# A new sequence of steps, and new banks, for the five engines of a hybrid decoder layer

## The diff under test

Only the strings of `ORDER` are replaced, all of them; the generators, the instructions, the DMAs and their sizes are the same. The table of before and the new one have the same letters in the same numbers. Of the 215 lines of the diff, these are the last strings of the mixer on TensorE, the last on GpSimd, and the first of the FFN on SyncE:

```diff
 ORDER = {
     "mixer": {
...
-            "1d0d1bbaabbM2abbabbM0abbabbM2abbabbM0abbabbM2abbabbM0abbabbM2abbabbM0abbabbM2abbabbM0abbabbM2abbabbM0abbabbM2abbabbM1bbbM0M2"
...
+            "e2baaeebe0e1bbe2bM0eeaae1M0bbaM2bbabM0babbabM1bbababM2babbabM0babbabM1bbababM2babbabM0bbababM1babbabM2bbababM0babbabM1babbbb"
...
-            "ggllllllmdohllollwwbbeMMMMMMMMMMMMMMbww"
...
+            "ldoollllhllbbllMllMMMeMMMMMMMMMMwwwwbww"
...
     "ffn": {
         "sp": (
-            "kkaaiiiiiiiiiifiiiiikaoaaaaaaaaooaooaooaooaaaaooaaooooooaaaaooaaooooooaaaaooaaooooooaaaaooaaooooooaaaaooaaooooooaaaafffffafooffooffooooggggggoogggooggooggooggoo"
...
+            "kkaafiiiiiiiiiiiiiiikaoaaaaaaaaffoofoofaoofoofafafffaaaaooooooaaooaaaaooooooaaooaaaaooooooaaooaaaaooooooaaooaaaaooooooaaooaaaaaoooooooogggggoogggooggooggoogggo"
```

More of the change, by code:

```diff
@@ new lines @@
+            "m1m0m2n1m0g2m1m0c2m1c0c1c2m0p1m0d2p0p1p0d1ddc1c2c0c1d2d2d2d0p2p0d2p1d0ddp0d2d1d2d1g2g1g2c0c1gg0c1gg0c1d2g0m0m2m0m2m1m0m2m1m0m2m1m0m2m1g0m2m1c0c2m1c0c1d2d2p0d2g2"
+            "g1g0p2p2d1gg1d2gd1d2g0p2c0c1c2c0ap1d2ag2p0n1m2m1m2m1m0m2m1m0m2m1m0n2m1m0m2c1c0c2bc1bam0g2bm0g2g1m0ap2d0g1bbd2d0bp0abgp0d2abg2p0p2gbp0p2p1g0e2abe0g2bm0m2m1m0m2m1"
+            "m0m2m1m0c2c1c0ac2bm1bm1m0m1p2p0m1n2g0p1c0c2bbc1c0m2bp1m2g0d2n0d2d1g0d1g0p1p2p0g1e2m1em1m0c1c0ec2m1m0m1c0m2m1m2g0m1p2p0m1g2p0c1c2c0c1p2m0m1g0m2m1g0p2p1gm2p1m2d2g"
@@ new lines @@
+            "2gd2e1e2g0d1p2p0p1n2p0c2c1c0c2aap1p1p0p1e2bn0p1eaep1p2g0e1m0m1m0m1m2m0m1m2c0m1c2bc1c0bm2m1g0m2g1m0m2e0p1ag2bg0m1e2bm1ec1egac2bc1bc2m1abbd1g2gd1d2abbe2e0d2g1abg1"
+            "e0m2m1em2m1m2em1m2p0p1n2m0p2m0m1p0bp1babm2p0m1g2ag1e2bbe2m1m2e0m1p2g1eam1ee2e1g0m2e1gd2bbd2ebeabd1g1gd1be2ae0bn1g2e0bg2ap1m2m1ec2c1ebm0c2c0m1am2m1m2p0m1p2m1bbc1"
+            "c0abbc1c0bm2m1m2p0p1bp2m0g1bm0m1g2m0p1e0m2c0c2c1ac0ag2d1e0d1d2g0e0g2d1m2m1m2em1m2em1g2p0p1n2p0m2m1p0p2bg1p0p2m1ap0p1bp2m0e1bm0g1e2ap0m1e2g0m1bbem1egbg1m2ge1m2e1"
@@ new lines @@
+            "g0am2e1g0d2bd2em0ed2m0e1e2am0e1m2m0ec2c0ebbc1c2n0abbm1m2g0e1m0e2g1am0e2bm1m0c1ec0ebc2c1g0bg2am0be0m1e0gabm1e0bm1eg1gm1eae2m1e0bbd2e1d0d2bac2c0ebec2c1d0abbp0p2p1"
+            "g0abg0e2p0p2babp1m0m2m0m2n0m1m2p0m1m2g0m1m2g0m1e2bm0g1g2am0e1bbm0egm0eabe0m1e0bm1e0ad1bbd1eed0abbd0g1gg0bae1be2g1e0am2m1m2m1c2c1bbec2ec1p0p2p1m0abbm0p2bap0bbc1c"
+            "2c0ac1bn2p0m1m2m1m2g1m0m1p2g0bm1c2c0c1abc2m0abg0m1m2g0e1e2m0g1e2d0d0d1ebebam2d1bm2m1g0m2g1m0am2g1bbe0m1e2am0bg1be2m0gg0egm0abbm1ee0abm1bp2p0n1p2am1p0p2bp1p0m2p1"
@@ new lines @@
+            "bp2p0m1m2ag1be2bm1e2g0d1abbd1p0em1d0ebam1m0bc2c1c0ac2bbm1g0bam0m1g2e0bm1e0g2abbm1e0abm2g1bem2egbm0e2ae0bm2e0g2abbm2ebabm2egm2be0e1m2ae0g1m2bd1eg2ed1d2m0c2abc0bc"
+            "1c2ad0bbp0p1p2m0am1p0bbp1babp2m0m1n0ag1c2c0c1bbc2p0abbm0m1m0g2m1ag0bbm2m1abg0m2be1m2ge1abbm2e1bam2ebg2egm2bbm1ae0d2abd1d0e2bd0g2bae0g2bm1m2c1c2bbec1ec2p0p1p2m0n"
+            "1p0bp1p2m0c1c0c2c1p0m0m2am0m2g1m0m2g1m0am2be1e0g2m1ag0m2m1n0g2bbc1c0c2ac1bbm0g2bam2m0d1e2bd1d0ebad0bebam0m2g0bm2g1m0abe2bm1e0g2m1abbe0m1gbaem1eg1bm0p1p0p1abbp0p"
@@ new lines @@
+            "1gp0p1m2ap0p2bp1m0m2m0n2bm0g1e2ap0be1bm2g1e0am2bbd1m2d1ebad1em2bg1m0c2c1c0ac2bbm1g0bam1be2m0g1abe2m0g1e2m0bgm0eabm0ebe0e2m0abbe2g0gm0abem1bem0e1bam2be0g1m2e0g1m"
+            "2m1d2abd2d1eed1be0m1c0c2ac1bc0p2p1p0bn2m1p2ap1bbbc0c2c1ac0bp2m1g0am0m1g0bbm1g2p0bam1bm2g0m1abbm2e1abgbm2e1g2abgbm2em0bem2abe0m1bae2bm0g1e2ad0bbd1d0eg0ed2abm0bm2"
+            "m1abm0bg2e1m0abbp2p1p0ac2c1bbc2bc1abp0p2p0m2am1g2bn1bm0p2bbm0ag2c0c1c2ac0bbm1m2g1e2m1m2g0m1e2m0g1n0am1bem0bd1ee0d1d2g0abc2bc0bac2c0bd2bam2m1g0m2bm1g0m2abbe1m2ge"
@@ new lines @@
+            "3u1u2u0u3u1u2u0u3u1u2u0u3ddda1u2u0u3da1u2u0u3u2da0a3u1du2u0u3u1u2u0u3u1u2u0du3u1u2u0du3a1u2u0u1da3u2u0a3da1u2du0u3u1u2u0u3u1u2u0u3u1u2u0u3u1ddda2u0u3u1da2u0u3u1"
+            "u0da3a1u2du0u3u1u2u0u3u1u2u0u3du1u2u0u3du1a2u0u3u2da1u0u3a1da2u0du3u1u2u0u3u1u2u0u3u1u2u0u3a1dddu2u1u0u3u2du1u0u3u2u1u2u0u1u3u2u0du1u3u2u1u3u0u2u1du3u0u2u3u0u1u"
+            "2u3du0u1u2u0u1u3u2u0du1u3u2u1u3u0u2u1du3u0u2u3u0u1u2u3du0u1u2u0g1g3u1u2g0u3dg1u0g2u1g3u2g0u1g3u2g0u1u2g3u1g0u2g3g1g2g0g3d1g2g0d1g3g2g0g1"
```

163 lines of the change are left out of this document (73 added, 90 removed).

## The computation

```python
def hybrid_layer(x, c, past_k, past_v, s0, dn_buf, ffn_buf, ...):
    sh1, sc1, gt1, sh2, sc2, gt2 = jnp.split(silu(c) @ w_ada + b_ada, 6)
    proj = (rms_norm(x, g_attn_norm) * (1.0 + sc1) + sh1) @ w_in
    o_sb = rms_norm(sb_attention(q, k_all, v_all, sb_bias, q_offset), g_sb_out)   # 8 heads x 64
    qkv_c, new_dn_buf = causal_dwconv(qkv_dn, dn_buf, w_dn_conv)                  # width 4
    o_dn, s_new = gated_delta_rule(qd, kd, vd, beta, log_a, s0)                   # 4 heads x 128
    x = x + gt1 * (concat(o_sb, rms_norm(o_dn) * silu(z_gate)) @ w_out)
    h2 = rms_norm(x, g_ffn_norm) * (1.0 + sc2) + sh2
    up, new_ffn_buf = causal_dwconv(h2 @ w_up, ffn_buf, w_ffn_conv)               # width 3
    u, gate = jnp.split(up, 2)
    return x + gt2 * ((silu(gate) * u) @ w_down), k, v, s_new, new_dn_buf, new_ffn_buf
```

## Baseline

| | us |
|---|---|
| median of 3 runs | 3143.53 (3134.28 to 3146.31) |
| the profiled execution, device time | 3143.28 |
| its span on the slowest core (core 0) | 3141.7 |
| spans of the other cores | 3090.5 to 3124.5 |
| TensorE busy | 2555.5 (81%) |
| VectorE, ScalarE, GpSimd busy | 2079.0 (66%), 2007.3 (64%), 991.2 (32%) |
| mean granted TensorE clock, core 0 | 0.946 |

### One profiled run, no edit

The page is one execution under the profiler, slowest core; times in us unless marked ns, Lnnn a source line. Parts: engine busy times, 40 slices in busy tenths (PEclk is TensorE's granted clock), DMA queues, the critical chain, the costliest instruction groups (busy, mean ns, idle before and its releaser), DMA issues.

```text
span 3141.7 us, 61173 instructions; the slowest of 8 cores (3090.5 to 3141.7 us)
## 1 busy us (share of the span) xinstructions
PE 2555.5 (81%) x23179; PEld 1885.0 (60%) x23179; DVE 2079.0 (66%) x4424; ACT 2007.3 (64%) x3694; POOL 991.2 (32%) x879
## 2 busy tenths in 40 slices
PE   1477887888888888898988888888863999899986
PEld 0246666666666666766666666676642656566563
DVE  2477776777767676677677666645422777777775
ACT  0243564766767687787887787768872555555562
POOL 0243332332432332332232222221213434333343
PEclk9678998999999999999999999989996999999997
DMA  9322312233443533542342443585798911112211
GB/s 159 86 81 75 79 50 64 68 86 84 88 93 80 102 80 76 110 102 55 88 95 66 107 105 88 124 160 117 136 170 163 161 61 61 61 61 65 85 35 54
DMA packets 201370, 289.07 MB, mean 92 GB/s; under 512 B 32048, under 2 KB 147588, under 8 KB 201079
## 3 DMA queue, kind: packets, MB, share of 16 engines
q0 software_dynamic: 67184, 106.46, 21.2%
q1 hardware_dynamic: 133895, 178.70, 19.3%
HBM read 336.94 MB, written 54.60 MB: 125 GB/s over the span
## 4 chain that ended last, share of the span: by engine, by line
PE 28%; DVE 25%; ACT 19%; issue 11%; DMA 8%; POOL 7%; another core or an unknown queue 2%; SPq 1%; DVEq 0%; POOLq 0%; ACTq 0%
PE pt L156 14%; PE po L156 8%; PE z L156 6%; ACT AR L156 6%; DVE CE L156 5%; DVE C L156 4%; ACT E L156 3%; POOL E L156 3%; DVE AR L156 2%; DMA AR<-krec 2%; DMA xt<-krec 2%; ACT Fc L156 2%; DVE A L156 2%; DVE sc L156 2%
## 5 line engine op out<-in xcount | busy, mean ns | idle before, releaser
L156 ACT ACTIVATE AR<-z 128x1024 bf16<-128x1024 f32 (+1 forms) x576 | 570.2, 999 | 139.9 <-PE z L156 129.1
L156 ACT ACTIVATE AR<-AR 128x1024 bf16<-128x1024 bf16 (+3 forms) x299 | 305.6, 1022 | 12.4 <-DVE AR L156 9.9
L156 PE MATMUL z<-AR,cbf 128*128 128x512 bf16 (+1 forms) x1120 | 300.3, 387 | 13.3 <-ACT AR L156 12.9
L156 DVE TENSOR_TENSOR AR<-AR 128x1024 bf16<-128x1024 bf16 x256 | 207.1, 809 | 100.6 <-ACT AR L156 85.3
L156 DVE SCALAR_TENSOR_TENSOR C<-pt,wfc,C 128x256 f32<-128x256 f32 x394 | 185.8, 480 | 62.8 <-ACT C L156 56.0
L156 POOL DMA_INDIRECT SK<-cache_k,s_idx x64 | 63.7, 996 | 486.0 <-PE pt L156 329.6
L156 PE MATMUL z<-QTa,AR 128*128 128x256 bf16 (+1 forms) x1152 | 171.4, 273 | 52.5 <-DMA AR<-krec 27.3
L156 POOL TENSOR_TENSOR E<-E,C 128x512 f32<-128x512 f32 (+1 forms) x99 | 120.1, 1213 | 295.0 <-ACT E L156 295.0
L156 DVE SCALAR_TENSOR_TENSOR CE<-pt,wdc,CE 128x256 f32<-128x256 f32 (+1 forms) x390 | 177.3, 461 | 32.7 <-ACT CE L156 23.9
L156 PE MATMUL z<-wdn,A 128*128 128x512 bf16 x704 | 164.8, 379 | 17.0 <-DVE A L156 16.9
L156 PE MATMUL pt<-winb,HR 128*128 128x512 bf16 (+1 forms) x792 | 167.3, 354 | 7.6 <-DVE CE L156 2.1
(11 more groups left out here) (558 smaller groups left out, 6653.4 us busy)
## 6 DMA issues: line engine op xcount, KB each, us to landing
AR<-krec SPq DMA_DIRECT2D x288, 192.0 KB
xt<-xp SPq DMA_DIRECT2D x47, 512.0 KB, 3.6
krec<-rec SPq DMA_DIRECT2D x32, 384.0 KB, 2.6
xt<-krec SPq DMA_DIRECT2D x30, 384.0 KB
xr<-x1d SPq DMA_DIRECT2D x34, 256.0 KB, 3.3
CE<-w_ada POOLq DMA_DIRECT2D x16, 512.0 KB, 9.7
x1d<-xt SPq DMA_DIRECT2D x16, 512.0 KB, 3.2
yp<-yo SPq DMA_DIRECT2D x32, 256.0 KB, 2.4
```

The costliest lines, as they stand in the source:

```text
L156: ins = make(*a, **kw)
```

## Forecast, written ahead of the run

TensorE, busy 2555.5 of 3141.7 us, was taken as the bound, its idle time as what can change. Terms -22 + 5 - 8 + 8 + 0 = -17, with a few us for freed DMA -22, gave 3121 us; range 3065 to 3178.

## On the chip

The edit saved 1.5% of the run time.

| | us |
|---|---|
| the changed kernel, median of 4 runs | 3102.01 (3088.60 to 3160.29) |
| the kernel before, median of 4 runs | 3144.92 (3134.28 to 3191.62) |
| ratio, with its 95% interval | 0.9849 (0.9807 to 0.9892), some 47 us less |
| its profiled execution | device 3096.70, span 3095.1 on core 1 |

The account below looks back on a forecast made before the run.

Parts of the forecast that it names:

- Mixer: Stretch from 129 to 2251 us: conv gain and losses at the inverse and V cancel, 0 us, bounds -40 and +40.
- a third of 30.9 us: Mixer's conv fills: more room since their bank's last fill saves a third of TensorE's waits there, -10 us.
- Crumbs that any order keeps in part: Mixer: its 278 us of TensorE idle are scattered short waits that any order partly keeps, hence bounds of 40 us.
- The inverse and V: Mixer: closer inverse fills and less work between correction and product with V, +10 us, half of 20 us.
- The crumbs go too: Rival: better-fitted durations also remove a fifth of the mixer's 278 us idle, -56, about 3065 us; chance 0.12.
- FFN, steady groups: Half of the waits for VectorE's banks and for `A2` goes, -22 us in seven groups, bounds -51 and 0.
- Most of the 20.0 us should go: FFN's five steady groups: most of TensorE's 20.0 us of waits for banks VectorE has not freed should vanish.
- The `f` steps: FFN: at their new place one `f` step waits for a load slowed by full DMA, +5 us, bounds 0 and +60.
- Transition: Mixer's end into FFN: -8 us for work run during `w_ada` loads, +8 for weight loads moved behind them.
- paces the stretch anyway: From 2251 to 2387 us: `w_ada` loading sets the pace, so added attention and sample work hides there, -8 us.
- the five `b` steps are hidden by the last store: Transition: five `b` steps behind the last `M` are hidden by the 9 us in which the last store lands.
- The signs to look for: Changed profile: `C` waits below 12 us, groups of 74 us, about 136 us from first `M` to join, and others.

## Afterwards

### Why the prediction was right and where it was wrong

The total is right: 3121 us forecast, 3102 measured, within the range and within the forecast's own 3095 to 3138. Its working is not, and it said so in advance: "wrong would be the forecast if the stretch up to 2000 moved by more than 25 us either way". At 1600 us of work core 0 stands at 1973 before and 1928 now, 45 us; by the medians of the cores it is 39. Terms that missed in both directions made a sum that looks good: it was luck.

- **Mixer, 0 us (bounds -40 and +40).** The step that failed. Measured -41 at 1800 us of work. The conv's fills were the right place, priced at -10 as "a third of 30.9 us". The fall of 25.0 us in these waits is four fifths. The samples' `ssp` (-14.1) and `AR` at the score banks (-17.2) had no term at all, though two of the rows of about 20 us are theirs. "Crumbs that any order keeps in part" put a lid on the gain that no row showed.
- **The inverse and V, +10.** The waits at V came as foreseen and larger (41.2 us in the whole mixer, from 3.4; 18.6 more in 600 to 2000). But most of it is what no longer stands at the score banks, and taken away at V it returns there. ScalarE, busy 1108.8 of 1400 us, is what attention waits for at either place. The inverse's waits did not grow: those for its tiles `PTn`, `MT`, `MTb` and `Pn` add up to 24.6 us before and 18.3 now. The count behind that half of the term is not like for like: 212 fills have one or no other fill between, and before it is 153 of them; 138 is the number with exactly one.
- **"The crumbs go too"**, the rival at 0.12, was the better picture of the mixer: its price there (a fifth of 278 us, -56) is nearer to the 41 measured than the 0. Its argument, durations fitted to this kernel, was not tested as such; the runs show the sequence of letters as the carrier, not the choice of banks.
- **FFN, steady groups, -22.** The FFN with the `f` steps is near in size (-17 forecast, -21.6 measured), but the term is wrong in its reason and twice too large. "Most of the 20.0 us should go": the waits for a bank are 22.1, and it is those for `A2` that fell, from 11.4 to 2.9. A steady group went from 76.9 to 75.2 us, and the third to the sixth together from 307.7 to 301.6, some -11 if carried to seven. The rest of the FFN's 22 us stands where no term was: the first group (-4.4) and the end (-8.7), where the last `d` step no longer stands behind all the `g` steps, which no run tested as the cause. The Trainium skill's advice ("Perfetto Trace Analysis", section Optimizing Tensor Performance) to rotate independent groups through the banks would have given 28 us by my reading. The trace does not agree here: with 337 of 396 fills in a round of four instead of 240 the waits for a bank rose by 6.5 us in four groups, with VectorE busy 81% of them (245.33 of 302 us).
- **The `f` steps, +5.** Measured +3.9 for the second group (78.7 for 74.8), with one wait of 1.9 us for a load; what the new sequence gains in a group is in that difference too. Right in size and place. The bound of +60 was far too wide for this sequence, but with the old sequence around them the same steps cost 12.
- **Transition, 0.** Measured +10. The gain of -8 for work hidden under the loads of `w_ada` did not come: the first `M` starts with 33 us more of work left, and the stretch takes 32 us more. Its premise, that `w_ada` "paces the stretch anyway", is not what TensorE's waits show: 7.5 us of 136 were for `w_ada`, 24.9 for attention's own loads, so little of the stretch was a wait for `w_ada` to hide work under. From the last `M` to the first conv copy 17 us more pass (11.3 to the join, 5.6 behind it). The run that puts the weights back gives 9 of them as their cost (+8 was forecast, with a bound of +30). The rest has another cause, and one is seen: that "the five `b` steps are hidden by the last store" was wrong, since they end 11 us after the last `M` and their own store must land as well. The Trainium skill's rule that all issuing engines share the 16 DMA engines ("DMA: Bandwidth & Descriptors", section Issuing engines are not separate DMA queues) is borne out here, with a store of SyncE's that lands in 8.7 us behind GpSimd's loads and in 3.7 with `w_out` and three of the pairs out of the way. But the whole of it did not come back when the loads went first.
- **The signs to look for.** Right: a DMA share near 1 from the join to the end of the first group (1.06 and 1.03), the wait for `fso` under 10 us, a second group under 80 us, `CE` down and `AR` at `po` up. Between the two values named: steady groups of 75.2 us (74 if right, 77 if given back). Wrong: waits for `C` below 12 us; 136 us from the first `M` to the join (173) with TensorE busy 93 (109).
